# Encoder block on eight cores: narrower outer score bands, a shorter last unit and a re-cut LayerNorm tail

## Chip, cores and metric

The kernel runs on all 8 NeuronCores of one Trainium2 chip. Each core computes its own share of the tokens with the same instruction stream and the cores exchange nothing. The metric is the device time of one execution in microseconds (us), that of the slowest core. Engines are named as in the profile: PE (TensorE matmul; PEld is its weight load), DVE (VectorE), ACT (ScalarE), POOL (GpSimd), SP (SyncE, which here only issues DMAs).

## The reference, cut to what matters

One layer (`DEPTH` = 1, `D_MODEL` = 1024) on a prompt of 512 tokens and a sample of 1024 tokens, all in float32:

```
h = rmsnorm(x)
a_val, a_glu, z_a, q, k, v, z_b, g_logits = split(h @ w_in)
c   = depthwise_conv31(a_val * sigmoid(a_glu)) + dw_b
y_a = (silu(layernorm(c)) * silu(z_a)) @ w_pw_a
y_b = (neighbourhood_attention(q, k, v, rpb) * silu(z_b)) @ w_o_b
merged = sigmoid(g_a) * y_a + sigmoid(g_b) * y_b
y = rmsnorm(x + merged @ w_out) * final_g
```

Attention runs on a grid 64 tokens wide. A query sees 8 rows x 16 columns of keys around it, clamped at the borders. The kernel works on blocks of 16 query columns. Block 0 (columns 0 to 15) needs the key columns 0 to 22, the two middle blocks 31 columns each, and block 3 the columns 41 to 63.

## The kernel before, in words

**Shares.** Each core owns 4 grid rows (256 tokens, `OWN`) and reads 9 rows of keys (576 tokens, `KV`). A product of float32 operands is made from high and low parts: operand X is split into X_hi and X_lo (`h`, `xg`, `ws`, `pt`, `vs` have type float32r), and three products (lo x hi, hi x lo, hi x hi, `PASSES`) are added up in PSUM. A weight piece (128 x 1024) is loaded by an SP DMA into `raw`, its high part is copied by ACT (`split_hi`, L568), its low part is made by POOL (`split_lo`, L493) or, for a few pieces, by DVE (L821). Four slots (`NS`) are used in turn, and `split_hi` of a piece stands three pieces ahead (`LEAD`) in ACT's order. Tensors in `work` are plain float32; a product of two of them is issued as two matmul instructions (L1208, L1214, L1256, L1343, L1351, L1359).

**Stages.** First the value projection, the RMSNorm sums and the normalised `h`; then eight units, one for each pair of heads; then the projection of branch B (tiles YB 0 to 7), of branch A (YA 0 to 7), and the output projection (OUT). A "tile" of the input projection is 24 matmuls (8 k-steps x 3 passes) into one PSUM bank: K (two halves of 288 columns), Q, ZB, ZA, GA, GB (256 columns), A and GLU (286 columns).

**A unit.** `unit_order` writes the steps out by hand: K, Q, ZB, SCORES of blocks 0 and 1, a tile, SCORES of 2 and 3, a tile, TURN (transposes of the probabilities) of 0 and 1, a tile, TURN of 2 and 3, VALUES of 0 and 1 (product of probabilities and values), two tiles, VALUES of 2 and 3, OUT_B. The five tiles of unit i are A and GLU of i + 1 and ZA, GA, GB of i; unit 6 has no GB tile and the last unit has GB of 6, then ZA, GA, GB of 7. Every engine goes through the same list in this order, with its own work at each step: ACT takes results from PSUM (tanh for the gates, exp and normalisation of the scores, copies of the turned probabilities) and splits a weight piece at each tile; DVE adds the position bias to the scores with a row minimum (L915), finishes gates (L886), adds up the value products (`gated_out`, L941 and L946), splits low parts, and in between does the depthwise convolution tap by tap (L860, `taps_at`: which taps after which step). The engines run their queues in order, so an instruction that waits holds up everything behind it.

**Banks.** `make_plan` hands out the 8 PSUM banks: `pg0` to `pg2` in turn to the tiles, `pa0` to `pa2` in turn to score blocks, turned blocks and the LayerNorm products, `pO` to the value products, `pC` to the two accumulators of the convolution. `claim` on PE waits until the bank's last reader is done.

**LayerNorm over channels** (last unit and YB). POOL and, for the last tile, DVE (L872) add the eight channel tiles of the convolution into `csum`; PE spreads the sum with a product by ones (MEAN, L1343); DVE makes deviations in two halves (L1072); ACT squares them into `sq` (L771); DVE folds the eight tiles of squares to one in three adds of 1024, 512 and 256 columns (L1080); PE sums over channels (VAR, L1351, inside tile YB 3); DVE, POOL (L552) and ACT (L781) make the inverse deviation; PE spreads it (RLN, L1359, inside YB 5); DVE multiplies (L1090), ACT applies Silu (L786), DVE the gate of branch A (L1097), and ACT (L791) and DVE (L1100) split the result for YA. Tiles YB 0 to 2 are started for k = 0 to 6 before the last head pair is ready (`tb_lo`, L951) and finished afterwards.

Of the kernel before, what the change touches and what calls it, by code (L numbers as in the profile page):

```python
# [23 lines left out]
P = 128  # L24
D = 1024
KT = D // P
CORES = 8
GRID = 64
# [19 lines left out]
QB, BAND = 16, 32  # L48
BLOCKS = GRID // QB
BAND_START = [0, 8, 24, 32]  # L50
KIND = [0, 1, 1, 2]
KINDS = 3
E_COLS = 48
KEYS = KEY_ROWS * BAND
# [33 lines left out]
def unit_tiles(i):  # L88

    if i == PAIRS - 2:  # L90
        return [("A", i + 1), ("GLU", i + 1), ("ZA", i), ("GA", i)]
    if i == PAIRS - 1:
        return [("GB", i - 1), ("ZA", i), ("GA", i), ("GB", i)]
    return [("A", i + 1), ("GLU", i + 1), ("ZA", i), ("GA", i), ("GB", i)]


def unit_order(i):

    x = unit_tiles(i) + [None]
# [46 lines left out]
def make_plan():  # L146
# [11 lines left out]
    for i in range(PAIRS):  # L158
        for name, n in unit_order(i):
# [38 lines left out]
def build(nc, xt_d, xo_d, w_d, ng_d, par_d, et_d, mask_d, fg_d, y_d):  # L198
    with ExitStack() as ctx:
# [82 lines left out]
        mask = take(KINDS * KEYS).rearrange("p (k n) -> p k n", k=KINDS)  # L282
        et = take(2 * KEY_ROWS * E_COLS).rearrange("p (b r w) -> p b r w", b=2, w=E_COLS)
        b_at = at[0]
        bt = take(2 * KINDS * KEYS).rearrange("p (b k n) -> p b k n", b=2, k=KINDS)
# [14 lines left out]
        assert ln_at + (KT + 2) * OWN <= b_at + KINDS * KEYS and at[0] <= 21820  # L300
# [63 lines left out]
        def probs_of(j):  # L364

            at_col = BAND_START[j] - SPAN_START[j // 2]
            return tt[:, j, :].rearrange("p (r w) -> p r w", w=SPAN)[:, :, at_col:at_col + BAND]
# [51 lines left out]
        def _(sp):  # L419
# [43 lines left out]
            sp.dma_start(mask, mask_d.rearrange("p (k n) -> p k n", k=KINDS)).then_inc(mask_in, 16)  # L463
# [26 lines left out]
        def _(pool):  # L490
# [5 lines left out]
            def biases(i):  # L496
# [8 lines left out]
                for kd in range(KINDS):  # L505
                    e = et[:, i % 2, :, QB - 8 * kd:QB - 8 * kd + BAND]
                    nc.gpsimd.tensor_tensor(bt[:, i % 2, kd, :].rearrange("p (r w) -> p r w", w=BAND),  # L507
                                            mask[:, kd, :].rearrange("p (r w) -> p r w", w=BAND), e,
                                            ALU.subtract).then_inc(bias_ok, 1)
# [24 lines left out]
            for p in range(NP_):  # L534
# [4 lines left out]
                if p == 8:  # L539

                    spans = tt.rearrange("p (u j) (r w) -> p u j r w", u=2, w=SPAN)
                    nc.gpsimd.memset(spans[:, :, 0, :, BAND:SPAN], 0.0).then_inc(pad_ok, 1)
                    nc.gpsimd.memset(spans[:, :, 1, :, 0:SPAN - BAND], 0.0).then_inc(pad_ok, 1)
# [6 lines left out]
                if ORDER[p] == ("YB", 6):  # L550
# [11 lines left out]
        def _(act):  # L562
# [95 lines left out]
            def move_lo_products(i, j0):  # L658
# [5 lines left out]
                for hd in range(2):  # L664
                    rows, other = slice(HD * hd, HD * hd + HD), slice(HD * (1 - hd), HD * (1 - hd) + HD)
                    nc.scalar.activation(osum[rows, :], bank["pO"][other, hd * 2 * P:hd * 2 * P + P], ACT.Copy).then_inc(
# [109 lines left out]
            for m in range(KT):  # L776
                split_hi(PIECE[("YB", m)] + LEAD)
                if m == 3:
# [38 lines left out]
        def _(dve):  # L817
# [51 lines left out]
            def add_conv(i):  # L869
                dve.wait_ge(tap_ok, CONV_STEPS * (i + 1))  # L870
                dve.wait_ge(csum_ok, i)
                nc.vector.tensor_tensor(csum, csum, c[:, i, :], ALU.add).then_inc(csum_ok, 1)  # L872

# [599 lines left out]
```

## Time and profile before

| | us |
|---|---|
| median of 3 runs (lowest, highest) | 401.46 (401.34, 403.32) |
| the profiled execution's own time | 400.41 |
| its span, slowest core (core 3) | 398.6 |
| spans of the eight cores | 395.7 to 398.6 |

The profile is of one execution on core 3. Its span runs from the first to the last instruction; the execution's own time is 1.8 us longer. The views used below are the page's busy times, the table of waits, busy times by stretch of time, the chain of work that ended last, and the timeline. In the timeline a matmul's length includes the run-out of the pipeline, so that the pace of a stream is the distance between the starts of its groups (in the chain the pieces are cut that way). Times are us from the start of the span.

### The profile page before, as it was taken

What the parts mean: (1) busy time and instruction counts of PE and PEld (TensorE: products, weight loads), DVE (VectorE), ACT (ScalarE), POOL (GpSimd) and SP (SyncE); (2) the same over time, 40 slices, a digit from 0 to 9 for tenths busy, and PEclk for the clock granted to TensorE, in tenths of its full rate; (3) what the DMA queues carried; (4) which work ended last, traced back from release to release, by engine and by line L of the source; (5) the groups of instructions that cost most, each with busy time, mean ns of one, the idle gap of its engine ahead of it and who ended that gap; (6) DMA issues with size and microseconds to landing.
All of it is one profiled execution on the core that took longest, in us unless ns stands there. A gap on an engine that the chain in (4) does not pass through costs nothing.

```text
span 398.6 us, 7425 instructions; the slowest of 8 cores (395.7 to 398.6 us)
## 1 busy us (share of the span) xinstructions
PE 382.9 (96%) x2762; PEld 365.8 (92%) x2762; DVE 276.3 (69%) x650; ACT 229.2 (58%) x418; POOL 242.6 (61%) x136
## 2 busy tenths in 40 slices
PE   5999999999999999999999999999999899899993
PEld 5788888999999999999999999999999898899882
DVE  0697674787578767957858857858679576755653
ACT  3762565377458457548557547647645754754432
POOL 2248205566867967876776776786756549386301
PEclk9899999999999999999999999999999999999998
DMA  7976426549445436535544535544533335546612
GB/s 195 304 193 225 164 93 184 198 134 287 132 150 168 163 105 195 179 111 166 160 143 138 185 123 164 162 157 146 157 102 111 110 104 159 188 150 197 188 72 105
DMA packets 25283, 63.46 MB, mean 159 GB/s; under 512 B 2720, under 2 KB 9632, under 8 KB 25248
## 3 DMA queue, kind: packets, MB, share of 16 engines
q1 hardware_dynamic: 23504, 59.82, 47.9%
q10 hardware_dynamic: 1744, 3.18, 2.3%
q8 instruction: 22, 0.36, 0.4%
q14 instruction: 13, 0.11, 0.1%
HBM read 59.58 MB, written 3.41 MB: 158 GB/s over the span
## 4 chain that ended last, share of the span: by engine, by line
PE 82%; DVE 7%; ACT 4%; issue 3%; DMA 2%; POOLq 0%; POOL 0%; SPq 0%; DVEq 0%; ACTq 0%
PE pg L1179 57%; PE pg L1187 5%; PE pg L1232 5%; PE pa L1273 3%; PE pO L1296 3%; PE pa L1283 3%; DMA work<-ng 2%; DVE work L1080 2%; PE pa L1232 1%; PE pC L1187 1%; PE pa L1187 1%; ACT ws L568 1%; DVE pt L923 1%; DVE pC L860 1%; DVE work L1072 1%
## 5 line engine op out<-in xcount | busy, mean ns | idle before, releaser
L493 POOL TENSOR_TENSOR ws<-raw,ws 128x1024 fp32r<-128x1024 f32 x82 | 200.2, 2449 | 119.7 <-ACT ws L568 119.6
L1179 PE MATMUL pg<-h,ws 128*128 128x256 f32 (+2 forms) x1920 | 247.9, 288 | 1.4 <-DVE h L1100 1.4
L1179 PEld LDWEIGHTS pg<-h,ws 128*128 128x128 f32 x1920 | 243.0, 190 | 1.9 <-DVE h L1100 1.8
L568 ACT ACTIVATE ws<-raw 128x1024 fp32r<-128x1024 f32 x95 | 99.3, 1051 | 19.6 <-PE pa L1197 7.2
L860 DVE SCALAR_TENSOR_TENSOR pC<-work,pC 128x256 f32<-128x256 f32 x224 | 94.9, 482 | 0.7
L635 ACT ACTIVATE work<-work 128x288 f32<-128x288 f32 x32 | 17.1, 536 | 19.5 <-DVE work L915 19.5
L821 DVE TENSOR_TENSOR ws<-raw,ws 128x1024 fp32r<-128x1024 f32 x13 | 19.6, 1505 | 7.4 <-ACT ws L568 7.3
L1232 PE MATMUL pg<-ws,xg 128*128 128x512 f32 x72 | 21.9, 414 | 2.7 <-ACT xg L578 2.7
L1179 PE MATMUL pg<-xg,ws 128*128 128x256 f32 x168 | 21.5, 285 | 0.9 <-POOL ws L493 0.9
L1187 PE MATMUL pg<-ws,h 128*128 128x512 f32 x96 | 21.9, 389 | 0.0
L1179 PEld LDWEIGHTS pg<-xg,ws 128*128 128x128 f32 x168 | 20.6, 192 | 1.1 <-POOL ws L493 1.1
L1187 PEld LDWEIGHTS pg<-ws,h 128*128 128x128 f32 x96 | 18.0, 188 | 3.7
L507 POOL TENSOR_TENSOR work<-work 128x288 f32<-128x288 f32 x24 | 21.3, 914 | 0.0
L1232 PEld LDWEIGHTS pg<-ws,xg 128*128 128x128 f32 x72 | 14.1, 199 | 6.3 <-ACT xg L578 3.0
L923 DVE TENSOR_TENSOR pt<-pa,pt 120x384 fp32r<-120x384 f32 x32 | 16.3, 551 | 3.8 <-ACT pt L647 3.8
L612 ACT ACTIVATE xg<-pg 128x288 fp32r<-128x288 f32 x16 | 6.4, 402 | 20.9 <-PE pg L1179 20.9
L647 ACT ACTIVATE pt<-pa 120x384 fp32r<-120x384 f32 x32 | 13.9, 486 | 7.7 <-PE pO L1296 7.7
L904 DVE TENSOR_TENSOR xg<-pg,xg 64x256 fp32r<-64x256 f32 x16 | 6.7, 422 | 15.0 <-ACT xg L622 14.8
L892 DVE SCALAR_TENSOR_TENSOR xg<-pg,xg 128x288 fp32r<-128x288 f32 x16 | 7.2, 453 | 14.2 <-ACT xg L612 14.2
L639 ACT ACTIVATE work<-work 128x288 f32<-128x288 f32 x32 | 15.7, 538 | 0.7
L521 POOL TENSOR_TENSOR vs<-work,vs 120x768 fp32r<-120x768 f32 x8 | 12.4, 1545 | 6.1 <-ACT vs L655 6.1
L1273 PE MATMUL pa<-xg 128*128 128x288 f32 x96 | 15.7, 299 | 0.0
(140 smaller groups left out, 418.6 us busy)
## 6 DMA issues: line engine op xcount, KB each, us to landing
raw<-w SPq DMA_DIRECT2D x95, 512.0 KB, 4.2
work<-v_d SPq DMA_DIRECT2D x48, 60.0 KB
v_d<-work ACTq DMA_DIRECT2D x8, 256.0 KB, 2.4
work<-xt SPq DMA_DIRECT2D x7, 288.0 KB, 10.2
work<-et SPq DMA_DIRECT2D x8, 216.0 KB, 3.6
work<-xo SPq DMA_DIRECT2D x1, 1024.0 KB, 8.4
raw<-w SPq DMA_DIRECT2D x2, 256.0 KB, 6.7
work<-fg SPq DMA_DIRECT2D x1, 512.0 KB, 5.5
```

Of the source, the lines that this page charges most:

```text
L493: nc.gpsimd.tensor_tensor(ws[:, p % NS, 1, :], raw[:, p % NS, :], ws[:, p % NS, 0, :].bitcast(F32), ALU.subtract).then_inc(w_lo[p % NS], 1)
L507: nc.gpsimd.tensor_tensor(bt[:, i % 2, kd, :].rearrange("p (r w) -> p r w", w=BAND), mask[:, kd, :].rearrange("p (r w) -> p r w", w=BAND), ...
L568: nc.scalar.activation(ws[:, p % NS, 0, :], raw[:, p % NS, :], ACT.Copy).then_inc(w_hi, 1)
L635: nc.scalar.activation(probs_of(j), probs_of(j), ACT.Exp, scale=-1.0, bias=mn[:, j:j + 1], accum_out=rsum[:, j:j + 1]).then_inc(exp_ok, 1)
L639: nc.scalar.activation(probs_of(j), probs_of(j), ACT.Copy, scale=rinv[:, j:j + 1]).then_inc(p_ok, 1)
L821: nc.vector.tensor_tensor(ws[:, p % NS, 1, :], raw[:, p % NS, :], ws[:, p % NS, 0, :].bitcast(F32), ALU.subtract).then_inc(w_lo[p % NS], 1)
L860: nc.vector.scalar_tensor_tensor(out, at_k, par[:, i, k:k + 1], acc, ALU.mult, ALU.add).then_inc(tap_ok, 1)
L923: nc.vector.tensor_tensor(pt[0:CK, :, :, 1, j % 2, :], bank_of(("T", i, j))[0:CK, 0:CHUNKS * P].rearrange("p (g h q) -> p g h q", g=CHUNKS ...
L1179: mm = nc.tensor.matmul(out, ws[:, p % NS, wpart, k * P:(k + 1) * P], src[:, k, xpart, cols], start=(k == 0 and xpart == 1), stop=(k == KT ...
L1187: mm = nc.tensor.matmul(out[0:rows, :], src[:, k, xpart, t0 + xpart * lo_shift:t0 + xpart * lo_shift + rows], ws[:, p % NS, wpart, k % 2 * ...
L1232: mm = nc.tensor.matmul(bank_of(("V", 0, t))[:], xv[:, k, xpart, t0:t0 + P], ws[:, p, wpart, k % 2 * CH:(k % 2 + 1) * CH], start=(k == 0 a ...
L1273: mm = nc.tensor.matmul(bank_of(("S", i, j))[:, 0:KEYS].rearrange("p (r w) -> p r w", w=BAND), qq[:, i % 2, qpart, j, :], keys, start=(qpa ...
```

## The change

Five edits are made together.

1. The two outer query blocks read 24 key columns instead of 32 (`BAND`, block 3 from column 40 on). Their scores, bias tables and masks shrink from 288 to 216 columns; the padding of the span of 40 is cleared in four memsets instead of two.
2. GB of 6 moves from the last unit to unit 6, whose order becomes that of units 0 to 5. The last unit has the tiles ZA, GA, GB only, and none between VALUES 0 and VALUES 2 except the start of YB 0.
3. The mean is made of two products: ones by `csum` of seven tiles, and ones by the last channel tile. DVE's last add into `csum` goes.
4. The squares: ACT writes the squares of tiles 4 and 5 into a PSUM bank (DSQ); DVE adds the others to it in three adds of 512 columns, each with one operand in PSUM, and leaves two tiles; VAR becomes four products instead of two. ACT squares after VALUES 0 and VALUES 2 instead of after the last GB tile, and splits YB 3 after VALUES 0.
5. The value products of the last half pair use `pC`. The LayerNorm steps inside YB each move one step earlier (VAR after k = 1 of YB 3 instead of after k = 5; RLN after k = 3 of YB 4 instead of after k = 0 of YB 5), and the Silu, gate and split steps are dealt out anew.

```diff
-QB, BAND = 16, 32
-BAND_START = [0, 8, 24, 32]
+BAND_START, BAND = [0, 8, 24, 40], [24, 32, 32, 24]
...
-    if i == PAIRS - 2:
-        return [("A", i + 1), ("GLU", i + 1), ("ZA", i), ("GA", i)]
     if i == PAIRS - 1:
-        return [("GB", i - 1), ("ZA", i), ("GA", i), ("GB", i)]
+        return [("ZA", i), ("GA", i), ("GB", i)]
...
-                p.take(("O", i, n), "pO", False)
+                p.take(("O", i, n), "pC" if (i, n) == (PAIRS - 1, 2) else "pO", False)
...
+    p.rotate_a("DSQ")
...
-                if ORDER[p] == ("YB", 6):
+                if ORDER[p] == ("YB", 5):
                     pool.wait_ge(*bank_free("VAR"))
...
-                    if (name, i) == ("GB", PAIRS - 1):
-                        for n in range(2):
-
-                            act.wait_ge(*((dev_ok, 1) if n == 0 else bank_free("MEAN")))
-                            nc.scalar.activation(sq[:, 4 * n:4 * n + 4, :], c[:, 4 * n:4 * n + 4, :], ACT.Square).then_inc(dsq_ok, 1)
-
-            TA_AT_ACT = {4: [("silu", 0), ("silu", 1), ("silu", 2), ("silu", 3)],
-                         5: [("silu", 4), ("silu", 5), ("hi", 0), ("silu", 6), ("silu", 7), ("hi", 1)],
-                         6: [("hi", 2), ("hi", 3)]}
+                    if (name, pair, i) == ("VALUES", PAIRS - 1, 0):
+                        split_hi(PIECE[("YB", 3)])
+
+                        act.wait_ge(dev_ok, 1)
+                        nc.scalar.activation(sq[:, 0:4, :], c[:, 0:4, :], ACT.Square).then_inc(dsq_ok, 1)
+                    if (name, pair, i) == ("VALUES", PAIRS - 1, 2):
+                        act.wait_ge(*bank_free("MEAN"))
+                        nc.scalar.activation(bank_of("DSQ")[:].rearrange("p (k t) -> p k t", k=2), c[:, 4:6, :],
+                                             ACT.Square).then_inc(dsq_ok, 1)
+                        nc.scalar.activation(sq[:, 4:6, :], c[:, 6:8, :], ACT.Square).then_inc(dsq_ok, 1)
+
+            TA_AT_ACT = {3: [("silu", 0), ("silu", 1), ("silu", 2), ("silu", 3)],
+                         4: [("silu", 4), ("silu", 5), ("hi", 0), ("hi", 1)], 5: [("silu", 6), ("silu", 7), ("hi", 2)],
+                         6: [("hi", 3)]}
             for m in range(KT):
-                split_hi(PIECE[("YB", m)] + LEAD)
-                if m == 3:
+                if m:
+                    split_hi(PIECE[("YB", m)] + LEAD)
+                if m == 2:
                     act.wait_ge(rln_ok, 1)
...
-                    dve.wait_ge(dsq_ok, 2)
-                    for n in (4, 2, 1):
-                        nc.vector.tensor_tensor(sq[:, 0:n, :], sq[:, 0:n, :], sq[:, n:2 * n, :], ALU.add).then_inc(dsum_ok, 1)
-                        dve.wait_ge(dsum_ok, {4: 1, 2: 2, 1: 3}[n])
-                if m == 2:
+                    part = bank_of("DSQ")[:].rearrange("p (k t) -> p k t", k=2)
+                    for n in range(3):
+                        dve.wait_ge(dsq_ok, max(2, n + 1))
+                        if n:
+                            dve.wait_ge(dsum_ok, n)
+                        nc.vector.tensor_tensor(part if n < 2 else sq[:, 4:6, :], sq[:, 2 * n:2 * n + 2, :], part,
+                                                ALU.add).then_inc(dsum_ok if n < 2 else bank_free("DSQ")[0], 1)
+                if m == 1:
                     dve.wait_ge(st_done, 2)
...
-                if m == 4:
+                if m == 3:
...
-                for what, q in {5: [("gated", 0), ("gated", 1), ("gated", 2), ("lo", 0)],
-                                6: [("lo", 1), ("gated", 3), ("lo", 2), ("lo", 3)]}.get(m, ()):
+                for what, q in {4: [("gated", 0), ("gated", 1)], 5: [("gated", 2), ("lo", 0), ("lo", 1)],
+                                6: [("gated", 3), ("lo", 2), ("lo", 3)]}.get(m, ()):
...
-                if (PAIRS - 1, CONV_STEPS - 1) in ks:
-                    add_conv(PAIRS - 1)
...
-                        pe.wait_ge(csum_ok, KT)
+                        pe.wait_ge(csum_ok, KT - 1)
+                        pe.wait_ge(tap_ok, CONV_STEPS * KT)
                         claim("MEAN")
-                        nc.tensor.matmul(bank_of("MEAN")[:, 0:OWN], ones, csum, start=True, stop=True).then_inc(st_done, 1)
+                        nc.tensor.matmul(bank_of("MEAN")[:, 0:OWN], ones, csum, start=True, stop=False)
+                        nc.tensor.matmul(bank_of("MEAN")[:, 0:OWN], ones, c[:, PAIRS - 1, :], start=False,
+                                         stop=True).then_inc(st_done, 1)
...
-                pe.wait_ge(dsum_ok, 3)
+                pe.wait_ge(*bank_free("DSQ"))
                 claim("VAR")
                 for t in range(2):
-                    mm = nc.tensor.matmul(bank_of("VAR")[:, t:t + 1], sq[:, 0, t * P:(t + 1) * P], ones[:, 0:1], start=True,
-                                          stop=True)
+                    for n in range(2):
+                        mm = nc.tensor.matmul(bank_of("VAR")[:, t:t + 1], sq[:, 4 + n, t * P:(t + 1) * P], ones[:, 0:1],
+                                              start=(n == 0), stop=(n == 1))
...
-                           {(3, KT - 2): variances, (5, 1): spread_deviation})
+                           {(3, 2): variances, (4, 4): spread_deviation})
```

## Rows read from the trace of the kernel before

**Rows 1.** The page, busy time: engine, us, share of the span, instructions.

```profile
PE 382.9 (96%) x2762; PEld 365.8 (92%) x2762; DVE 276.3 (69%) x650; ACT 229.2 (58%) x418; POOL 242.6 (61%) x136
```

**Rows 2.** Waits of PE, 275 to 352 us: us in total, times, longest.

```profile
PE pg L1179 <- DVE h L1100: 1.4, 2, 1.1
PE pa L1283 <- DVE work L915: 1.2, 1, 1.2
PE pg L1179 <- POOL ws L493: 0.9, 1, 0.9
PE pa L1351 <- DVE work L1080: 0.7, 1, 0.7
PE pO L1296 <- DVE work L946: 0.5, 1, 0.5
PE pa L1283 <- DVE pt L923: 0.4, 1, 0.4
```

**Rows 3.** Busy time by stretch, units 5 and 6: length, engines, PE clock, DMA.

```profile
228.14:259.65 31.51, 31.51 (x254) 31.51 (x254) 22.97 (x66) 19.30 (x39) 23.78 (x14) 1.00 0.50 153
259.65:288.96 29.31, 28.86 (x231) 28.69 (x230) 20.81 (x61) 17.87 (x37) 22.28 (x13) 1.00 0.49 156
```

**Rows 4.** The chain that ended last, PE pieces: start us, us, what.

```profile
33.35 1.01 PE pO L1214 x10
...
41.74 0.48 PE pC L1256 x2
...
228.14 12.11 PE pg L1179 x96
240.24 0.81 PE pa L1273 x6
...
248.92 2.88 PE pg L1179 x24
251.80 0.66 PE pa L1283 x6
252.46 0.72 PE pO L1296 x6
...
336.75 0.45 PE pa L1359 x2
```

**Rows 5.** Timeline of the last unit: start us, us, engine, line, instructions [idle before].

```profile
301.59 0.42 DVE L886 SCALAR_TENSOR_TENSOR work<-work,pg 128x256 f32<-128x256 f32 x1 [0.36 <-ACT work L605]
...
304.83 0.98 ACT L639 ACTIVATE work<-work 128x288 f32<-128x288 f32 x2
...
305.72 1.04 ACT L568 ACTIVATE ws<-raw 128x1024 fp32r<-128x1024 f32 x1
...
306.56 0.42 DVE L867 TENSOR_TENSOR work<-pC,work 128x256 f32<-128x256 f32 x1
...
307.01 2.49 DVE L872 TENSOR_TENSOR work<-work 128x256 f32<-128x256 f32 x1
...
309.42 0.44 DVE L915 CUSTOM_DVE_ANT_0 work<-pa,work 128x288 f32<-128x288 f32 x1
...
309.93 0.54 PE L1283 MATMUL pa<-work 128*120 128x128 f32 x3 [1.16 <-DVE work L915]
```

**Rows 6.** Timeline from the last VALUES to the start of YA.

```profile
319.00 2.34 DVE L1072 SCALAR_TENSOR_TENSOR work<-pa,work 128x1024 f32<-128x1024 f32 x2
...
325.13 0.43 DVE L951 TENSOR_TENSOR xg<-work,xg 128x256 fp32r<-128x256 f32 x1 [0.48 <-ACT xg L671]
325.47 6.55 DVE L1080 TENSOR_TENSOR work<-work 128x1024 f32<-128x1024 f32 x3
326.13 8.15 POOL L493 TENSOR_TENSOR ws<-raw,ws 128x1024 fp32r<-128x1024 f32 x3 [5.10 <-ACT ws L568]
...
345.42 1.23 DVE L821 TENSOR_TENSOR ws<-raw,ws 128x1024 fp32r<-128x1024 f32 x1 [1.31 <-ACT ws L568]
...
348.50 1.74 PE L1179 MATMUL pg<-h,ws 128*128 128x256 f32 x12 [0.22 <-DVE h L1100]
```

More of the change, by code:

```diff
@@ L45 @@
 CH = 512
-QB, BAND = 16, 32
+QB = 16
 BLOCKS = GRID // QB
-BAND_START = [0, 8, 24, 32]
+BAND_START, BAND = [0, 8, 24, 40], [24, 32, 32, 24]
 KIND = [0, 1, 1, 2]
 KINDS = 3
-E_COLS = 48
-KEYS = KEY_ROWS * BAND
+E_COLS = 40
+KIND_E, KIND_W = [16, 8, 8], [24, 32, 24]
+KIND_AT = [KEY_ROWS * sum(KIND_W[:kd]) for kd in range(KINDS + 1)]
+KEYS = [KEY_ROWS * w for w in BAND]
+BIAS = KIND_AT[KINDS]
 SPAN = 40
@@ L281, in build @@
         ln_at = at[0]
-        mask = take(KINDS * KEYS).rearrange("p (k n) -> p k n", k=KINDS)
+        mask = take(BIAS)
         et = take(2 * KEY_ROWS * E_COLS).rearrange("p (b r w) -> p b r w", b=2, w=E_COLS)
         b_at = at[0]
-        bt = take(2 * KINDS * KEYS).rearrange("p (b k n) -> p b k n", b=2, k=KINDS)
+        bt = [take(BIAS)]
+        take(KT * OWN + 2 * OWN - 2 * BIAS - 2 * KEY_ROWS * E_COLS)
+        bt_end = at[0]
+        bt.append(take(BIAS))
         t_at = at[0]
@@ L298, in build @@
         sqj = work[:, c_at:c_at + CH]
-        assert ln_at + (KT + 2) * OWN <= b_at + KINDS * KEYS and at[0] <= 21820
+        assert ln_at + (KT + 2) * OWN <= bt_end and at[0] <= 21820
         bank = {n: ctx.enter_context(nc.psum_tensor(n, [P, CH], F32))
@@ L539, in _ @@
                 if p == 8:
-                    spans = tt.rearrange("p (u j) (r w) -> p u j r w", u=2, w=SPAN)
-                    nc.gpsimd.memset(spans[:, :, 0, :, BAND:SPAN], 0.0).then_inc(pad_ok, 1)
-                    nc.gpsimd.memset(spans[:, :, 1, :, 0:SPAN - BAND], 0.0).then_inc(pad_ok, 1)
+                    for j in range(BLOCKS):
+                        left = BAND_START[j] - SPAN_START[j // 2]
+                        pad = slice(0, left) if left else slice(BAND[j], SPAN)
+                        nc.gpsimd.memset(tt[:, j, :].rearrange("p (r w) -> p r w", w=SPAN)[:, :, pad], 0.0).then_inc(pad_ok, 1)
                     biases(0)
@@ L665, in move_lo_products @@
                     rows, other = slice(HD * hd, HD * hd + HD), slice(HD * (1 - hd), HD * (1 - hd) + HD)
-                    nc.scalar.activation(osum[rows, :], bank["pO"][other, hd * 2 * P:hd * 2 * P + P], ACT.Copy).then_inc(
+                    nc.scalar.activation(osum[rows, :], bank_of(("O", i, j0))[other, hd * 2 * P:hd * 2 * P + P], ACT.Copy).then_inc(
                         vlo_moved, 1)
@@ L867, in taps @@
                         nc.vector.tensor_tensor(c[:, i, :], acc_even, odd, ALU.add).then_inc(tap_ok, 1)
[L869 to L872, printed above, removed]
             def glu(i):
@@ L939, in gated_out @@
                         rows, at_col = slice(HD * hd, HD * hd + HD), (2 * hd + part) * P
-                        nc.vector.tensor_tensor(osum[rows, :] if part else bank["pO"][rows, 0:P], osum[rows, :],
-                                                bank["pO"][rows, at_col:at_col + P], ALU.add).then_inc(part_ok, 1)
+                        nc.vector.tensor_tensor(osum[rows, :] if part else b[rows, 0:P], osum[rows, :],
+                                                b[rows, at_col:at_col + P], ALU.add).then_inc(part_ok, 1)
                 dve.wait_ge(part_ok, 4 * n + 4)
@@ L1411, in window_mask @@
         ok = row_ok[:, None, :, None] & col_ok[None, :, None, :]
-        tiles.append(np.where(ok, 0.0, BIG).reshape(1, OWN_ROWS * QB, KEYS).repeat(2, 0).reshape(P, KEYS))
+        tiles.append(np.where(ok, 0.0, BIG).reshape(1, OWN_ROWS * QB, KEYS[j]).repeat(2, 0).reshape(P, KEYS[j]))
     return np.concatenate(tiles, 1).astype(np.float32)
```

34 lines of the change are left out of this document (18 added, 16 removed).

## The prediction

> **What bounds the kernel now.** I read the page's busy times first: PE is busy for 96% of the span, and no other engine for more than 69% [rows 1]. So time is won only by fewer or shorter products, or where PE waits. The table of waits, from 275 us to the end of the first YA tile, shows where those are: six kinds, 5.1 us in sum, every one behind DVE or POOL in the last unit and the LayerNorm tail [rows 2]. The stretches by unit show the other side: unit 5 takes 31.51 us with PE busy throughout, unit 6 29.31 us with 28.86 busy [rows 3]. Units 1 to 5 have no wait, so there only the length of products counts.
>
> The chain gives the pace of an undisturbed stream: 12.11 us for K, Q and ZB, 2.88 for a tile of 24 products of 256 columns (0.120 each), 0.81 for six score products of 288 columns (0.135 each), 0.66 for six transposes, 0.72 for the value products, 0.45 for one float32 product of 256 columns, which is two instructions [rows 4]. With these I work out what the waits cost. Unit 6 is unit 5 less one tile: 31.51 - 2.88 = 28.63, so 0.7 is lost. The last unit begins at 288.96 (end of the second stretch in [rows 3]), and YA 0 ends twelve products after 348.50 [rows 6], at 349.94: 60.98 us. At the paces: 12.11, thirteen tiles 37.44, scores, turns and values 2 x (0.81 + 0.66 + 0.72) = 4.38, MEAN and RLN 0.90, VAR 0.41 (four one-column instructions at 0.10, below): 55.24. Lost: 5.7. Together 6.4 us, 1.25 times the idle time that the waits list, since the pipeline runs out at each wait.
>
> Why the waits are long is in the timeline. DVE's add into `csum`, both operands in SBUF, begins just after a POOL split and takes 2.49 us; DVE adds and splits of 256 columns take 0.42 or 0.43 [rows 5, 6]. The three adds of squares, again SBUF with SBUF, take 6.55 us beside three POOL splits [rows 6]. The deviations, with one operand in PSUM, take 1.17 for 1024 columns [rows 6].
>
> **The change part by part.**
>
> *Bands.* 48 score products (2 blocks, 3 passes, 8 units) go from 288 to 216 columns. No row has a one-instruction product of that width on these operands. From 288 to 256 columns the price falls by 0.015; 40 columns further it would be 0.101. Ten products of one column take 1.01 us, 0.101 each [rows 4]: that is the weight load's own pace, a floor. I take 0.103, so 48 x 0.032 = 1.5 us saved, all of it on PE. The other end is the float32 pace: two instructions of 288 columns take 0.48 [rows 4], so 0.36 for 216, which would cost 48 x 0.225 = 10.8 us more. I take the cheap end since the rows of the same operands at 256 and 288 columns follow their width; the other is a rival below. The narrower DVE, ACT and POOL work in units 0 to 6 is worth nothing: PE hides it. The two more memsets are small clears on POOL ahead of the first bias tables, hidden the same way.
>
> The Trainium skill, "TensorE: Matmul & The Clock Gate", section LDWEIGHTS, puts a weight load at columns / 1.2 ns, which is 107 ns for 128 columns. By that estimate narrowing stops at 0.107 and saves 1.3 us instead of 1.5; the one-column row stands at 0.101, a little under it.
>
> *Mean as two products.* One more float32 product on PE: +0.45 [rows 4]. It removes the 2.49 us add from DVE [rows 5]. *VAR* gets four more one-column instructions: 4 x 0.10 = +0.4. Both lie on PE's path: +0.9 in all.
>
> *GB of 6 to unit 6.* PE's tiles stay the same in number. Unit 6 becomes a unit like 5, whose two tiles between the VALUES steps cover `gated_out`; its 0.7 is won. Its weight piece, DMA, ACT split and POOL split move with it. The last unit loses the tile between VALUES 0 and 2, but `pC` for the last products removes the wait there for `gated_out`; nothing else waits on that bank, since the convolution's last tap is needed for MEAN anyway.
>
> *What waits in the new last unit.* I take U as its start (288.96 in the old trace) and put the queues together from the old rows.
> - TURN of block 1 needs the bank of the scores of block 2, which DVE frees. Now ZA is the tile between the two SCORES, so DVE meets ZA's gate, and four taps behind it, before those scores. ACT ends the normalisation of blocks 0 and 1 at U + 16.85 [rows 5], about 0.2 earlier with narrow blocks; then its weight split (1.04), the tanh (0.4), then DVE's gate (0.42), three taps at 0.4 and the last add 0.42: U + 20.1. The bank is free 0.5 later, as 309.42 to 309.93 shows [rows 5]: 20.65. PE is there at 12.11 + 2 x 0.72 + 2 x 2.88 + 0.33 = 19.65. So it still waits 1.0, against 1.16 now: the stalled add is gone, and the gate and ACT's split stand in its place.
> - ACT and DVE turn block 0 late for the same reason: TURN of block 2 waits some 0.2, against 0.4.
> - The next VALUES, the copies and `gated_out` bring the deviations to U + 29.7, where they are at 30.04 now [rows 6]. ACT then squares one half (1.1) before it moves the last low products; the low half of the last head pair is ready at about U + 35.2, against 36.60 now (end of 325.13 + 0.43) [rows 6]. PE has done its 21 products each of YB 0, 1 and 2 by 34.6 and waits 0.6. It doesn't wait there now.
> - YB 3's weights are split right after VALUES 0, so the POOL wait of 0.9 goes [rows 2]. The three adds with one operand in PSUM take half of 1.17 and some start-up, 0.7 each: 37.1, while PE comes to VAR at 37.05. That wait of 0.7 shrinks to 0.1.
> - RLN starts at U + 41.7. In the old trace DVE's split of YA 1 starts 8.83 after RLN (336.59, the chain's 336.75 less the start-up, to 345.42) [rows 4, 6]. Now ACT has one weight split and one copy more ahead of it, 1.45, and behind it DVE needs 2.5 to the third `ta` pair: 41.7 + 8.83 + 1.45 + 2.5 = 54.5. PE reaches k = 4 of YA 0 at 41.7 + 0.45 + 1.44 + 3 x 2.88 + 1.44 = 53.7. Wait 0.8, against 1.35 in two.
>
> Sum of idle time: 1.0 + 0.2 + 0.6 + 0.1 + 0.8 = 2.7, with the run-out 3.4. Against 6.4 that wins 3.0. **The sum:** -3.0 - 1.5 + 0.9 = -3.6, say -3.7 with the last unit's narrower work on ACT. Against the profiled execution's 400.41 us that is 396.7. Its time lies 1.05 below the median of the runs shown, 401.46, and the step carries over: 397.8.
>
> **The rivals.**
> 1. *The narrow products fall to the float32 pace* (slower). Place: the 48 score products of the outer blocks. All one-instruction products on split operands in the trace have 256 columns or more, and the transposes of 128 columns take 0.11, 0.86 ns a column where 256 columns take 0.47 [rows 4], so width and time need not go together. Price +10.8 instead of -1.5; the longer SCORES give the queues some time, say 0.5: -3.0 + 0.9 + 10.8 - 0.5 = +8.2, 409.7 us. It decides against the change from about 0.2 us a product on. Against it: 512, 288 and 256 columns are all priced by width.
> 2. *The waits come back in full.* The queue order in the last unit (ZA's gate before the second scores, the square before the low products) gives 6.4 again: -1.5 + 0.9 = -0.6, 400.9 us. For it: two of my five waits come from the new order itself. Against it: the long adds beside POOL [rows 5, 6] are gone whatever the order. A middling price of the narrow products, 0.19, comes out close by: 48 x 0.055 = 2.6 lost, -3.0 + 0.9 + 2.6 = +0.5, 402.0.
> 3. *All waits go*, because ACT and DVE run ahead further than I have it: -6.4 - 1.5 + 0.9 = -7.0, 394.5 us.
>
> **How the numbers follow.** The forecast has 0.56, the first rival 0.18, the second 0.18, the third 0.08. The range must leave out no more than 2 in 10: it goes from 394.5 (third rival) to 402.0 (second, with the middling price) and leaves out the float32 pace. The likeliest sign's own range is 396 to 399.4. A measurement of this kernel can tell about 0.5%, 2.0 us. Faster by more: the forecast, the third rival and a little of the second, 0.66. Within: most of the second, 0.15. Slower by more: the first rival and the tail of the second, 0.19.
>
> **What would show it.** In the changed profile the L1273 rows should fall into two shapes, 288 columns and 216, and a SCORES piece of six be 0.72 long in the chain; 1.5 or more would be the first rival. Units 1 to 6 should be 31.4 each. The waits of PE should name DVE's scores before the second transposes (about 1.0), the last `tb` half (0.6) and `ta` (0.8), with no POOL wait and hardly one at VAR. The DVE adds of squares should take 0.7 each. If the waits sum to over 5 us, or units 1 to 5 are longer than before, the prediction is wrong.

## The result and the profile after

The changed kernel takes 397.34 us (median of 4 runs, 397.17 to 397.73), beside 401.53 us for the kernel before in the same session: ratio 0.9897, 95% interval 0.9859 to 0.9935. The forecast was 397.8, with a range of 394.5 to 402.0.

Spans of single executions scatter by some us from one core to the next, and most of that scatter comes ahead of the first A tile, which begins between 61 and 66 us in both kernels. So below I compare the **stretch**: the distance on PE from the first A tile to the first product of OUT, which the chain of every core shows. The kernel before (its slowest core):

```profile
64.19 18.51 PE pg L1179 x144
...
370.39 10.92 PE pg L1187 x48
```

and the changed kernel (its slowest core):

```profile
65.22 18.51 PE pg L1188 x144
...
259.77 12.11 PE pg L1188 x96
271.87 0.74 PE pa L1282 x6
...
291.12 12.12 PE pg L1188 x96
...
311.56 0.54 PE pa L1292 x3
...
315.41 0.43 PE pa L1356 x2
315.85 0.94 PE pa L1292 x6
...
328.41 1.05 PE pa L1366 x8
...
333.17 0.45 PE pa L1374 x2
...
367.64 10.92 PE pg L1196 x48
```

The stretch was 370.39 - 64.19 = 306.20 and is 367.64 - 65.22 = 302.42: 3.8 us shorter, and the same to 0.1 us on all eight cores. The medians differ by 4.2 us, 0.4 more; single executions of one kernel differ by more than that (401.34 to 403.32 for the kernel before). A SCORES piece, 0.81 before [rows 4], is 0.74, now three products of 216 columns and three of 288.

The page's busy times, answering to [rows 1], have PE at 97% and DVE 8.5 us less:

```profile
PE 382.4 (97%) x2768; PEld 365.8 (92%) x2768; DVE 267.8 (68%) x649; ACT 227.1 (57%) x419; POOL 239.6 (61%) x138
```

The waits of PE from 275 to 352 us in the changed kernel (waiting line, releaser: us in total, times, longest), which answer to [rows 2]:

```profile
PE pa L1292 <- DVE work L923: 0.8, 1, 0.8
PE pg L1188 <- DVE h L1111: 0.6, 1, 0.6
PE pg L1188 <- DVE xg L959: 0.3, 1, 0.3
PE pa L1366 <- DVE work L1091: 0.3, 1, 0.3
```

Six kinds with 5.1 us became four with 2.0. Busy times by stretch, unit 6, then the last unit up to RLN, answering to [rows 3]:

```profile
259.77:291.12 31.35, 31.35 (x254) 31.35 (x254) 23.22 (x66) 19.03 (x39) 23.44 (x14) 1.00 0.46 147
291.12:333.17 42.05, 40.70 (x325) 39.50 (x325) 25.47 (x69) 24.75 (x49) 25.19 (x12) 1.00 0.39 124
```

Unit 6 has no idle time left. What the last unit still loses, reckoned as in the prediction: it begins at 291.12, and YA 0 ends twelve products of 0.12 after 345.74, at 347.18, so 56.06 us. At the paces: 12.11, twelve tiles 34.56, scores, turns and values 2 x (0.74 + 0.66 + 0.72) = 4.24, MEAN and RLN 1.35, eight one-column products 0.81: 53.07. Lost: 3.0, after 5.7 there and 0.7 in unit 6 before.

The timeline around the moved LayerNorm steps shows the queues (start, us, engine, line, instructions, idle time before):

```profile
308.67 0.36 ACT L612 ACTIVATE work<-pg 128x256 f32<-128x256 f32 x1
309.07 0.42 DVE L894 SCALAR_TENSOR_TENSOR work<-work,pg 128x256 f32<-128x256 f32 x1 [1.71 <-ACT work L612]
...
311.05 0.45 DVE L923 CUSTOM_DVE_ANT_0 work<-pa,work 128x288 f32<-128x288 f32 x1
...
311.56 0.54 PE L1292 MATMUL pa<-work 128*120 128x128 f32 x3 [0.77 <-DVE work L923]
...
320.23 2.41 POOL L501 TENSOR_TENSOR ws<-raw,ws 128x1024 fp32r<-128x1024 f32 x1 [1.01 <-ACT ws L575]
320.61 2.35 DVE L1080 SCALAR_TENSOR_TENSOR work<-pa,work 128x1024 f32<-128x1024 f32 x2
...
326.07 1.50 DVE L1091 TENSOR_TENSOR pa<-work,pa 128x512 f32<-128x512 f32 x2
...
327.67 0.69 DVE L1091 TENSOR_TENSOR work<-work,pa 128x512 f32<-128x512 f32 x1
327.95 2.37 POOL L501 TENSOR_TENSOR ws<-raw,ws 128x1024 fp32r<-128x1024 f32 x1 [5.31 <-ACT ws L575]
```

Three things are to be seen. Ahead of the transposes of block 1, DVE idles 1.71 us for ACT's tanh, does ZA's gate and four more instructions, and only then the scores of block 2, whose bank PE waits for. The three adds of squares take 2.2 us instead of 6.55 [rows 6]. And POOL, which had three splits beside them before, is idle for 5.31 us, until the last add is under way.

One thing is needed to read the table below: its medians and ratios are of executions in the faster of the two states in which this program runs, and in the session of its last four rows the records show a mean granted clock of 0.95 to 0.98 on nearly every core, where it was about 0.99 and more in the others, and 407.46 us for the kernel before, so those four are compared by ratio and in stretches at a granted clock of 1.00.

### The profile page after: what moved, and what is told of

Its sections match the earlier page's. It is cut to its first block, busy times and chain, and to the rows that moved or that the text cites. A ratio compares the mean times of both kernels' runs of the same rounds, so it can differ in the third digit from the quotient of the medians.

```text
span 395.9 us, 7440 instructions; the slowest of 8 cores (391.8 to 395.9 us)
## 1 busy us (share of the span) xinstructions
PE 382.4 (97%) x2768; PEld 365.8 (92%) x2768; DVE 267.8 (68%) x649; ACT 227.1 (57%) x419; POOL 239.6 (61%) x138
## 4 chain that ended last, share of the span: by engine, by line
PE 85%; DVE 5%; ACT 4%; issue 3%; DMA 2%; POOLq 0%; POOL 0%; SPq 0%; DVEq 0%; ACTq 0%
PE pg L1188 60%; PE pg L1196 6%; PE pg L1241 5%; PE pO L1307 3%; PE pa L1292 3%; PE pa L1282 3%; DMA work<-ng 2%; PE pa L1241 1%; PE pC L1196 1%; PE pa L1196 1%; ACT ws L575 1%; DVE pC L873 1%; ACT pa L799 1%; DVE work L1147 0%; PE pa L1206 0%
## 5 line engine op out<-in xcount | busy, mean ns | idle before, releaser
L642 ACT ACTIVATE work<-work 128x216 f32<-128x216 f32 (+1 forms) x32 | 16.1, 504 | 18.6 <-DVE work L923 18.6
L834 DVE TENSOR_TENSOR ws<-raw,ws 128x1024 fp32r<-128x1024 f32 x13 | 17.2, 1323 | 8.6 <-ACT ws L575 8.5
L515 POOL TENSOR_TENSOR work<-work 128x216 f32<-128x216 f32 (+1 forms) x24 | 17.7, 772 | 0.0
L612 ACT ACTIVATE work<-pg 128x256 f32<-128x256 f32 (+1 forms) x24 | 9.3, 386 | 11.5 <-PE pg L1188 11.5
L646 ACT ACTIVATE work<-work 128x216 f32<-128x216 f32 (+1 forms) x32 | 14.7, 506 | 1.2
```

Of the source, the lines that this page charges most:

```text
L515: nc.gpsimd.tensor_tensor(table_of(bt[i % 2], kd), table_of(mask, kd), e, ALU.subtract).then_inc(bias_ok, 1)
L642: nc.scalar.activation(probs_of(j), probs_of(j), ACT.Exp, scale=-1.0, bias=mn[:, j:j + 1], accum_out=rsum[:, j:j + 1]).then_inc(exp_ok, 1)
L646: nc.scalar.activation(probs_of(j), probs_of(j), ACT.Copy, scale=rinv[:, j:j + 1]).then_inc(p_ok, 1)
L834: nc.vector.tensor_tensor(ws[:, p % NS, 1, :], raw[:, p % NS, :], ws[:, p % NS, 0, :].bitcast(F32), ALU.subtract).then_inc(w_lo[p % NS], 1)
```

## The experiments

Every ratio is against the kernel before on the same chip in the same session. The stretch is given where the granted clock lets it be compared.

| kernel | stretch, us | median, us | ratio to before, 95% interval |
|---|---|---|---|
| before | 306.2 | 401.5 | |
| changed | 302.4 | 397.34 | 0.9897 (0.9859 to 0.9935) |
| undo_bands | 303.8 | 399.55 | 0.9957 (0.9941 to 0.9972) |
| bands_only | 304.9 | 399.98 | 0.9992 (0.9959 to 1.0025) |
| bands16 | 302.3 | 397.49, one run | |
| undo_tile | 300.7 | 395.74 | 0.9870 (0.9850 to 0.9890) |
| undo_fold | 302.0 | 397.52, one run | |
| undo_mean | 302.9 | 397.98, one run | |
| swap_za_ga | 301.2 | 396.31 | 0.9886 (0.9853 to 0.9919) |
| three_orders | 299.5 | 394.71 | 0.9841 (0.9812 to 0.9870) |
| orders_no_psum | | 399.47 beside 407.46 | 0.9804 (0.9770 to 0.9838) |
| undo_pc | | 401.56 beside 407.46, one run | |
| early_split | | 406.10 beside 407.46, one run | |
| orders_tile_back | | 401.32 beside 407.46 | 0.9841 (0.9806 to 0.9875) |

### The bands: undone, alone, and narrower still

`undo_bands`, the changed kernel with the old bands:

```diff
-BAND_START, BAND = [0, 8, 24, 40], [24, 32, 32, 24]
+BAND_START, BAND = [0, 8, 24, 32], [32, 32, 32, 32]
...
```

> The changed kernel with all four bands 32 columns wide again (288-column scores, bias tables of 48 columns); the rest stays. Theory A, each narrow product costs about 0.11 us, near the pace of its weight load, and the narrower work on the other engines is hidden: the SCORES piece of six goes from 0.74 back to 0.81 us, 16 of them make +1.2 us, the waits of PE stay at 2.0 us, time 397.3 + 1.2 = 398.5 us. Rival, the narrower work of ACT and DVE in the last unit shortens the waits too: PE's waits rise by 0.5 us or more and the time to 399 or above. Rival, the bands are worth nothing: 397.3.

`bands_only` is the kernel before with this edit (and the tables and masks that go with it) alone:

```diff
-BAND_START = [0, 8, 24, 32]
+BAND_START, BAND = [0, 8, 24, 40], [24, 32, 32, 24]
...
```

> The kernel before with the narrow outer bands alone (edit 1). Theory A: 16 x 0.075 = 1.2 us less PE work and the waits of before unchanged at 5.1 us, 401.5 - 1.2 = 400.3 us. Rival, the bands also relieve the queues: waits below 4.5 us and a time under 399.7. Rival, narrow products cost as much as wide ones: 401.5.

`bands16` narrows the outer blocks to 16 key columns, 144 columns of scores; it leaves out the keys that these blocks have beyond 16 columns, so it is a measurement of the price of a product only:

```diff
-BAND_START, BAND = [0, 8, 24, 40], [24, 32, 32, 24]
+BAND_START, BAND = [0, 8, 24, 48], [16, 32, 32, 16]
...
```

> The changed kernel with outer bands of 16 columns: 144-column products on the same operands; the keys of the outer blocks beyond the 16 are left out of scores, softmax and values. Theory A, the weight load sets the floor: the SCORES piece stays at 0.74 us or falls by 0.02 at most, so unit length stays at 31.35 us. Rival, time follows the width above a fixed 0.013 us: 144/2.4 + 13 = 73 ns each, the piece falls to about 0.63 us and a unit to 31.1 us.

Undoing the bands costs 303.80 - 302.42 = 1.38 us of stretch, and the bands alone win 306.20 - 304.90 = 1.3 (304.9 on each of the cores 2 to 7; cores 0 and 1 had a granted clock of 0.96 and 0.95 and are left out. Two of the seven executions counted for that kernel took 403.5 us, so its ratio can't be told from 1). The waits of `undo_bands` are the same four, 0.8, 0.7, 0.3 and 0.3, and those of `bands_only` the six of [rows 2] to 0.1 us: the bands act through the length of their products alone. The score products of the changed kernel, by shape (busy us, mean ns of one with the run-out):

```profile
L1282 PE MATMUL pa<-xg 128*128 128x288 f32 x48 | 9.2, 300 | 0.0
L1282 PE MATMUL pa<-xg 128*128 128x216 f32 x48 | 7.8, 271 | 0.0
```

The same view of `bands16`, and the starts of two of its units in the chain:

```profile
L1282 PE MATMUL pa<-xg 128*128 128x288 f32 x48 | 9.5, 307 | 0.0
L1282 PE MATMUL pa<-xg 128*128 128x144 f32 x48 | 7.3, 261 | 0.0
...
259.74 12.11 PE pg L1188 x96
...
291.12 12.12 PE pg L1188 x96
```

The records include the run-out, so the pace is read from the units. A unit went from 31.51 [rows 3] to 31.36 with 216 columns: 0.15 / 6 = 0.025 a product, so 0.110 instead of 0.135. With 144 columns it is 31.38. A further 72 columns give nothing: these products have a floor at about 0.11 us. The float32 pace (0.36) is refuted.

The Trainium skill, "TensorE: Matmul & The Clock Gate", section LDWEIGHTS, puts a weight load at columns / 1.2 ns; the estimate from it, 0.107 and 1.3 us saved, agrees with these runs (1.3 and 1.4 us). The 0.103 that I took from the row of one-column products does not. That the weight load is what sets the floor is argued, not shown: no run changed the number of weight columns, and the transposes, with 120 weight columns, take 0.11 as well [rows 4, 5].

### The moved tile, undone

```diff
+    if i == PAIRS - 2:
+        return [("A", i + 1), ("GLU", i + 1), ("ZA", i), ("GA", i)]
     if i == PAIRS - 1:
-        return [("ZA", i), ("GA", i), ("GB", i)]
+        return [("GB", i - 1), ("ZA", i), ("GA", i), ("GB", i)]
...
```

ACT's split of YB 3 and its first square stand after GB of 7 again; the rest is as changed. The last unit so gets two things back: one tile more, and GB instead of ZA between the two SCORES.

> The changed kernel with GB of 6 back in the last unit (unit 6 has one tile fewer again; ACT splits YB 3 and squares after the last GB tile, as the order of pieces then asks); all else stays. Theory A, the queue reading: unit 6 waits 0.45 us for gated_out again (0.7 lost), but GB, which gives DVE nothing to do, stands between the two SCORES again, so DVE reaches the scores of block 2 at U + 18.1 and PE's wait before TURN of block 1 goes, and one more tile covers the LayerNorm chain, so that the waits for tb and VAR go; the wait at YA 0 (0.6) stays. Waits 0.45 + 0.6 against 2.0: faster by about 1.4 us, 395.9. Rival, the moved tile is a gain of its own: unit 6 loses 0.7 and the last unit wins nothing, 398.0 us or more.

It is faster than the changed kernel by 302.42 - 300.71 = 1.7 us of stretch (395.74 us). Its waits of PE in the same window:

```profile
PE pg L1190 <- DVE h L1113: 0.6, 1, 0.6
PE pO L1309 <- DVE work L956: 0.5, 1, 0.5
```

The wait before the transposes of block 1, the one for the last `tb` half and that of VAR are gone; the one in unit 6 (L1309) is back. And the stretches of unit 6 and of the last unit up to RLN (columns as above):

```profile
255.83:284.99 29.16, 28.69 (x230) 28.52 (x230) 21.06 (x61) 17.60 (x37) 21.96 (x13) 1.00 0.47 156
284.99:327.52 42.53, 42.53 (x350) 42.37 (x349) 27.59 (x75) 25.64 (x50) 26.14 (x13) 1.00 0.36 119
```

Unit 6 loses 31.36 - 2.88 = 28.48 to 29.16, 0.7 us, as before. But the last unit up to RLN takes 42.53, with one tile more than the changed kernel's 42.05: 42.53 - 2.88 = 39.65, that is 2.4 less. 0.7 - 2.4 = -1.7. **With the last unit in this order, the tile that fills unit 6 uncovers more there than it covers.** The next runs take the order apart from the tile.

### The order in the last unit

`swap_za_ga` puts GA between the two SCORES, a tile that ACT alone takes from PSUM in this unit, so that DVE has no gate to do ahead of the scores of block 2:

```diff
-        return [("ZA", i), ("GA", i), ("GB", i)]
+        return [("GA", i), ("ZA", i), ("GB", i)]
```

> The changed kernel with GA of 7 ahead of ZA of 7 in the last unit, so that the tile between the two SCORES has no gate on DVE. Theory A: DVE goes on with the four taps while PE computes the tile and reaches the scores of block 2 about 2 us earlier; PE's wait before TURN of block 1 (0.8) and the short ones before TURN of block 2 go, all behind moves up by about 1.2 us, and the waits of the LayerNorm tail (tb 0.3, VAR 0.3, YA 0 0.6) stay as they hang on the tail's own length: stretch 302.4 - 1.2 = 301.2 us, time about 396.2. Rival, the lost tile of the tail and not the gate's place makes the waits: no change, 302.4.

`three_orders` adds two moves: ACT's first square goes from VALUES 0 to VALUES 2, behind the low products of the last head pair, and DVE's split comes after the LayerNorm step of a tile instead of ahead of it.

```diff
-                split_lo(PIECE[("YB", m)] + LEAD)
                 if m:
                     layernorm(m)
+                split_lo(PIECE[("YB", m)] + LEAD)
...
```

> The changed kernel with three changes of order: GA ahead of ZA in the last unit; ACT's first square after it has moved the last low products instead of before; in YB, DVE's low split of a YA piece after the LayerNorm step of the same tile instead of before. Theory A: the first takes 1.2 us off, the second lets the last head pair be ready 0.6 us earlier, so the waits for tb and VAR (0.3 each) go, the third takes YA 1's split out of the way of the last two ta pairs, so the wait at YA 0 (0.6) goes: no wait left after the first units, stretch 302.4 - 2.8 = 299.6 us, time about 394.6, faster than both kernels and than the one with GB of 6 in the last unit (300.7). Rival, what is taken from one queue comes back on another (YA 1's weights late, VAR late): stretch above 300.7.

With the swap PE's list of waits has the last three of the changed kernel's four and not the first; 302.42 - 301.15 = 1.27 us. The wait is 0.8 of that. The transposes of blocks 2 and 3 are 0.28 more: they took 0.94 in the changed kernel's chain (the piece at 315.85), with DVE's copies of the first two blocks late, and now

```profile
314.35 0.66 PE pa L1292 x6
```

The rest, 0.2, I put down to the pipeline running out at the wait. With the three moves one row of waits is left:

```profile
PE pa L1366 <- DVE work L1091: 0.2, 1, 0.2
```

299.52 of stretch, 2.9 less than the changed kernel, and 394.71 us: by the stretch faster than both kernels. That is what the sum above has as lost in the changed kernel (3.0), to 0.1 us, so the account closes.

### The two LayerNorm edits, undone

`undo_mean` puts DVE's last add into `csum` back, behind the last tap, and has one MEAN product:

```diff
-                        pe.wait_ge(csum_ok, KT - 1)
-                        pe.wait_ge(tap_ok, CONV_STEPS * KT)
+                        pe.wait_ge(csum_ok, KT)
...
-                        nc.tensor.matmul(bank_of("MEAN")[:, 0:OWN], ones, csum, start=True, stop=False)
-                        nc.tensor.matmul(bank_of("MEAN")[:, 0:OWN], ones, c[:, PAIRS - 1, :], start=False,
-                                         stop=True).then_inc(st_done, 1)
+                        nc.tensor.matmul(bank_of("MEAN")[:, 0:OWN], ones, csum, start=True, stop=True).then_inc(st_done, 1)
...
```

> The changed kernel with DVE's last add into csum and one MEAN product, the rest as changed. Stretch in the changed kernel 302.4 us. Theory A: the add stands between the last tap and the scores of block 2 and meets the end of POOL's split of YB 0 (about 0.2 us of it left), so it takes about 0.65 us and PE's wait before TURN of block 1 grows by as much, while MEAN is 0.43 us shorter: stretch 302.6 us, PE's wait there 1.4 us. Rival, the add is held as long as before (2.49 us): wait 3.2 us, stretch 304.5.

`undo_fold` squares into SBUF, adds SBUF with SBUF in 1024, 512 and 256 columns, and has two VAR products (four instructions):

```diff
-                        nc.vector.tensor_tensor(part if n < 2 else sq[:, 4:6, :], sq[:, 2 * n:2 * n + 2, :], part,
-                                                ALU.add).then_inc(dsum_ok if n < 2 else bank_free("DSQ")[0], 1)
+                    for n in (4, 2, 1):
+                        nc.vector.tensor_tensor(sq[:, 0:n, :], sq[:, 0:n, :], sq[:, n:2 * n, :], ALU.add).then_inc(dsum_ok, 1)
...
```

> The changed kernel with the squares folded in SBUF again (adds of 1024, 512 and 256 columns, two VAR products), the rest as changed. Measure: the stretch on PE from the first A tile to the first OUT product, 302.4 us in the changed kernel and 306.2 before. Theory A, an SBUF with SBUF add waits for a POOL split that has begun: the adds begin 0.34 us after the last tb split, the first two (1.15 and 0.7) fit ahead of POOL's split of YB 4, the third meets it and ends about 2.4 us late; VAR waits 2.4 us more, less 0.5 for four VAR instructions: stretch 304.4 us, and the third add is 2.5 us long in the trace. Rival, the form of the adds is worth nothing where POOL is idle: the third add takes 0.4 us and the stretch is 301.9.

`undo_mean`: 302.89, 0.47 longer. The timeline has the add, again SBUF with SBUF, ahead of the scores that PE waits for, and a POOL split ahead of the add:

```profile
305.27 2.38 POOL L501 TENSOR_TENSOR ws<-raw,ws 128x1024 fp32r<-128x1024 f32 x1 [2.81 <-ACT ws L575]
...
307.60 0.43 DVE L885 TENSOR_TENSOR work<-work 128x256 f32<-128x256 f32 x1
307.94 0.45 DVE L928 CUSTOM_DVE_ANT_0 work<-pa,work 128x288 f32<-128x288 f32 x1
...
308.45 0.55 PE L1299 MATMUL pa<-work 128*120 128x128 f32 x3 [1.24 <-DVE work L928]
```

It takes 0.43, not 2.49 [rows 5]: ZA's gate has made DVE late, and the split is all but over (305.27 + 2.38 = 307.65). So in this order the second MEAN product, 0.43 on PE, buys 0.9 and wins 0.47. In the order of the kernel before, its worth was not run, but the traces show what is at stake. There the split starts 0.17 before the add,

```profile
306.84 2.38 POOL L493 TENSOR_TENSOR ws<-raw,ws 128x1024 fp32r<-128x1024 f32 x1 [2.97 <-ACT ws L568]
```

the add takes 2.49 [rows 5], and PE waits 1.2 and 0.4 behind it [rows 2]. `undo_tile` has the tiles in that order and no add. Its scores follow the convolution's last add at once, beside a split that has just begun, and neither wait is left (`bands_only` still has both):

```profile
302.44 0.42 DVE L882 TENSOR_TENSOR work<-pC,work 128x256 f32<-128x256 f32 x1
302.72 2.40 POOL L503 TENSOR_TENSOR ws<-raw,ws 128x1024 fp32r<-128x1024 f32 x1 [2.83 <-ACT ws L577]
302.78 0.45 DVE L925 CUSTOM_DVE_ANT_0 work<-pa,work 128x288 f32<-128x288 f32 x1
```

`undo_fold`: 301.99, **0.43 shorter**. My theory had the old adds stretched by POOL again and forecast a longer run; that fell. The adds and POOL's next split:

```profile
326.32 2.40 DVE L1085 TENSOR_TENSOR work<-work 128x1024 f32<-128x1024 f32 x3
...
328.32 2.65 POOL L500 TENSOR_TENSOR ws<-raw,ws 128x1024 fp32r<-128x1024 f32 x1 [5.32 <-ACT ws L574]
```

Adds of the old form take 2.40 when POOL is idle; it is the split that then starts beside the last of them which is held up (2.65 instead of 2.41). The 0.43 is VAR: 1.05 with eight instructions, 0.61 with four. The adds end no earlier in PSUM, and the PSUM form is worth nothing here.

### What shortened the adds

`early_split` is the kernel before, with YB 3 split by ACT ahead of the squares instead of behind them; POOL's split of that piece follows it:

```diff
                     if (name, i) == ("GB", PAIRS - 1):
+                        split_hi(PIECE[("YB", 3)])
                         for n in range(2):
...
             for m in range(KT):
-                split_hi(PIECE[("YB", m)] + LEAD)
+                if m:
+                    split_hi(PIECE[("YB", m)] + LEAD)
```

> The kernel before, with one line moved: ACT splits YB 3's weights right after the last GB tile instead of after the last unit. Theory A: POOL's split of YB 3 is done before DVE folds the squares, so POOL is idle there until YB 4's split: PE's wait for POOL at YB 3 (0.9) goes, the three adds take 2.4 us instead of 6.55 and the wait at VAR (0.7) goes; with the run-outs stretch 306.2 - 2.0 = 304.2 us. Rival, the adds are long because of their form (two operands in SBUF): they stay above 5 us and only the wait for POOL goes, or it moves to VAR: stretch 305.3 or more.

Its adds, and POOL's splits on either side (core 7):

```profile
320.29 4.78 POOL L493 TENSOR_TENSOR ws<-raw,ws 128x1024 fp32r<-128x1024 f32 x2 [0.91 <-ACT ws L568]
...
327.15 2.41 DVE L1082 TENSOR_TENSOR work<-work 128x1024 f32<-128x1024 f32 x3
...
330.32 4.76 POOL L493 TENSOR_TENSOR ws<-raw,ws 128x1024 fp32r<-128x1024 f32 x2 [5.25 <-ACT ws L568]
```

One line moved, and the same adds in the same kernel take 2.41 instead of 6.55 [rows 6]. On that core the last unit, at a granted clock of 1.00, reaches VAR after 41.17 us:

```profile
290.63:331.80 41.17, 39.60 (x320) 38.80 (x320) 29.87 (x74) 24.87 (x47) 22.91 (x11) 1.00 0.37 116
```

In the kernel before that was 332.08 - 288.96 = 43.12: 1.95 won, by the POOL wait and the VAR wait, neither of which PE's list shows any more. Its stretch as a whole says little, as the granted clock fell later on (0.93 from 336.9 to 347 us, 0.84 from there to OUT).

The Trainium skill, "SBUF — State Buffer", section Who interferes with whom, states that a DVE instruction with two SBUF inputs and a GpSimd instruction that reads SBUF exclude one another, and that the order of issue decides which is held up. These rows agree on both counts: 6.55 beside splits and 2.41 alone, 2.65 for the split that came second. It states also that a DVE instruction with at most one SBUF input, outside the 2-port perf modes, doesn't contend; the deviations above (2.35 for two, beside a split of 2.41) agree.

### The bank, and the best order without the two edits

`undo_pc` gives the last value products the bank `pO` again:

```diff
-                p.take(("O", i, n), "pC" if (i, n) == (PAIRS - 1, 2) else "pO", False)
+                p.take(("O", i, n), "pO", False)
```

> The changed kernel with the last value products in the same bank as the others again. Theory A: with no tile between, PE comes to them 3.2 us after the first ones and waits about 0.85 us for gated_out to free the bank; PE then reaches the last k-step of YB 0 later by that and no longer waits there (0.3): stretch 302.4 + 0.6 = 303.0 us. Rival, the bank makes no difference: 302.4.

The wait of 0.9 for `gated_out` comes back as reckoned, but the last unit up to RLN is no longer, at the same granted clock (changed kernel 42.05):

```profile
292.34:334.42 42.08, 40.38 (x325) 39.41 (x325) 25.45 (x69) 24.21 (x48) 24.63 (x12) 1.00 0.37 117
```

The waits for the last `tb` half and at VAR are not in its list: PE waits once there instead of twice later. What remains of the difference lies behind RLN, where the granted clock was 0.87, and can't be told.

`orders_no_psum` is `three_orders` with both LayerNorm edits undone, DVE's last add into `csum` now behind the scores of block 2:

```diff
+                if (name, i) == ("SCORES", 2):
+                    add_conv(PAIRS - 1)
...
```

> The kernel with three changes of order, with two edits of the change undone: the squares are folded in SBUF and VAR has two products again; MEAN has one product again, with DVE's last add into csum put behind the scores of block 2, where nothing waits for it. Theory A: with these orders neither edit buys a wait, so each only costs its products: 0.43 us for MEAN and 0.45 for VAR come off 299.5, stretch 298.65 us, time about 393.8. Rival, the adds meet a POOL split after all: the VAR wait rises to 2 us or more, or DVE's add is held for up to 2 us and PE waits before TURN: stretch above 299.5.

`orders_tile_back` is `orders_no_psum` with the tiles of units 6 and 7 as in the kernel before.

> The first kernel of this call, with GB of 6 back in the last unit between the two SCORES and GA behind ZA. Theory A: the last unit has no wait either way, and unit 6 loses its 0.7 us before the last VALUES again: stretch 298.65 + 0.7 = 299.35 us. Rival, the tile covers more in the last unit than it costs in unit 6: stretch below 298.65.

The last unit up to RLN of `three_orders`:

```profile
287.44:327.52 40.08, 39.92 (x326) 39.56 (x325) 25.32 (x69) 24.68 (x49) 25.13 (x12) 1.00 0.39 130
```

of `orders_no_psum`:

```profile
290.88:330.09 39.21, 39.07 (x319) 38.76 (x319) 26.33 (x70) 23.99 (x47) 24.64 (x12) 1.00 0.38 127
```

and of `orders_tile_back`:

```profile
287.90:329.56 41.66, 41.66 (x343) 41.55 (x343) 28.57 (x76) 24.91 (x49) 25.68 (x13) 1.00 0.37 120
```

`orders_no_psum` has no wait of PE from the last unit to OUT, and is 0.87 shorter than `three_orders` up to RLN: the four VAR instructions (0.44) and the second MEAN product (0.43). Its add into `csum` takes 0.92 behind the scores, where PE waits for nothing that it holds up. By ratio it is the best of all, 0.9804 beside 0.9841, though in a session of its own and with intervals that overlap. `orders_tile_back` needs 41.66 - 2.88 = 38.78 and loses 0.7 in unit 6: about 0.3 more than `orders_no_psum`, where I expected 0.7. The ratios (0.9841 and 0.9804) point the same way, but their intervals overlap. So the moved tile is worth some 0.3 us, counted up to RLN, and only once the order in the last unit leaves no wait; what it is worth in the whole stays open.

## Why the prediction was right, and where it was not

**The sum.** By the runs: bands -1.3, products of MEAN and VAR +0.87, lost time 6.4 to 3.0, that is -3.4. Together -3.8, close to the stretch's -3.78; the prediction had -1.5, +0.9 and -3.0, with 0.1 for narrower work, -3.7. The total is close partly because two terms were off in opposite directions.

- *Bands.* The step that took 0.103 for a product of 216 columns was mis-sized: it measured 0.110, a floor that 144 columns share, and 1.3 us. I had set aside the higher estimate for a row of one-column products of another operand type.
- *MEAN and VAR.* 0.43 and 0.44 for 0.45 and 0.4: right in size. What the four VAR instructions were to buy was wrong, below.
- *The waits.* Before the transposes of block 1 0.8 for 1.0, from ZA's gate as argued (the swap, which takes the gate away, removed it). The transposes of blocks 2 and 3 0.28 longer, for 0.2. The last `tb` half 0.3 for 0.6, VAR 0.3 for 0.1, `ta` 0.6 for 0.8; no POOL wait. In sum 2.3 for 2.7.
- *"GB of 6 to unit 6 ... its 0.7 is won"* was the step that failed. The 0.7 was won, but the tile was cover where it stood, and the waits that I put down to the new last unit were its price: 2.4. Taken together the move costs 1.7. More than half of the price is the order and not the missing tile: with GA instead of ZA between the two SCORES 1.27 of it goes, and once the last unit has no wait left the move wins some 0.3 (`orders_no_psum` beside `orders_tile_back`). I had charged the waits and never compared the unit with and without the tile, so the edit passed as a gain.
- *The cause of the long adds.* I read the rows as a matter of the operands: SBUF with SBUF is slow beside POOL, so one operand in PSUM cures it. The form matters only if a split runs at the same time; the earlier split of YB 3 had already removed that. I forecast 0.7 an add and 0.7 it was (0.75, 0.75, 0.69), and it proved nothing about why. By themselves the squares in PSUM cost 0.43. The mean's second product wins 0.47 in the changed order; in the order of the kernel before, the add that it removes had PE waiting 1.2 and 0.4, as I argued, and ZA's gate gave 0.8 of that back.
- *The bank `pC`*: I let it remove a wait. It moves one: with or without it, the last unit up to RLN differs by 0.03.

Bands aside, then, what made the kernel faster is the earlier split (1.95 up to VAR by itself, in the kernel before), the add that DVE no longer has ahead of the scores, and the LayerNorm steps each placed earlier. Only the first is shown by itself. The add was put back in the changed order alone, and the LayerNorm steps were not undone by themselves, so their share is argued from the smaller `ta` wait (1.4 to 0.6 in the lists).

**The rivals.** The float32 pace is refuted by the SCORES piece and by `bands16`. That the waits come back in full is refuted by the list. That all waits go was not the case for this order; `three_orders`, with one wait of 0.2 left, and `orders_no_psum` show that it was within reach.

## What to carry to other kernels

Before moving a tile into a gap, add up what it covers where it is: price both places, not just the one that gains. When an instruction is slow beside another engine, look whether the two can be kept apart in time before giving it another form; here one moved split did what a PSUM bank and wider sums on PE were meant to do. Price the order of steps on the other engines too: exchanging two tiles won 1.27 us here. And narrowing a product pays down to a floor, so find that floor with a product narrower than the one you want.

## What the runs showed that I had not expected

The floor of these products stands at 0.11 us, above the 0.101 of one-column products of plain float32 operands [rows 4]. And a unit at a granted clock of 1.00 kept its length to 0.01 us from run to run, 31.36 with the narrow bands in `orders_no_psum` as in the changed kernel, so a stretch at a clock of 1.00 can be compared where a total can't.
